# Sparse attention of sampled tokens: five key slots for the loaded halves instead of four

## The diff under test

The region of its own gets a third key slot (13 slots in all instead of 12); the ring keeps two. Key slots are handed out round robin in each region, so that a load in the own region now waits for the third half before it there, not the second. Room for it comes from `pair_score`, which becomes a view of the tile `o`.

```diff
-        rest = sb("keys_values", [P, 12, CHUNK_PAGES, GROUPS * HD])
+        rest = sb("keys_values", [P, 13, CHUNK_PAGES, GROUPS * HD])
         V_SLOTS = 16
         ring_turns = (0, 3, 5, 8, 11, 13)
...
-            key_slot = used[at_ring] % 2
+            key_slots = 2 if at_ring else 3
+            key_slot = used[at_ring] % key_slots
             used[at_ring] += 1
             before = ring_turns if at_ring else [x for x in range(V_SLOTS) if x not in ring_turns]
-            slots.append((region, at_ring, key_slot, 2 + list(before).index(v)))
+            slots.append((region, at_ring, key_slot, key_slots + list(before).index(v)))
...
-        pair_score = sb("pair_score", [P, PAIRS, 2 * CMP_BLOCKS // 2])
...
         o = sb("o", [P, 2, HD])
+        pair_score = o[:].rearrange("p a d -> p (a d)").rearrange("p (t n) -> p t n", t=PAIRS)
...
-                nc.vector.tensor_reduce(pair_score[:], small_ps[:].rearrange("p (t n c) -> p t n c", t=PAIRS, c=2),
+                nc.vector.tensor_reduce(pair_score, small_ps[:].rearrange("p (t n c) -> p t n c", t=PAIRS, c=2),
```

## The computation

```python
past_rows = cache_nsa_kv[j][page_table].reshape(bs, past, 4, NSA_KV_HEADS, HEAD_DIM)
rows_all = jnp.concatenate([past_rows, rows_new.astype(past_rows.dtype)], axis=1)
...
score = jnp.where(forced, FORCED_SCORE, ps)          # ps: compressed-block probabilities, summed
top_val, top_idx = lax.top_k(score, n_top)
ks = jnp.pad(rms_norm(rows[:, :, 2], g_k[1]), ...)   # keys are normalised before the scores
vs = jnp.pad(rows[:, :, 3], ...)
...
s = einsum(qb, kg) * scale + bias
p = masked_softmax(s, valid[:, :, None])
o_sel = einsum(p, vg)
o = gt[:, :, 0] * o_cmp + gt[:, :, 1] * o_sel + gt[:, :, 2] * o_win
```

## Baseline

| what | value |
|---|---|
| median of 3 runs | 3810.02 us (3807.48 to 3811.71) |
| profiled execution: time, span | 3808.96 us, 3806.7 us |
| first and last load of a half's cached keys issued into the own region | 971.8 and 1170.8 us |
| GpSimd's first and last scaling of keys in the own region | 982.4 and 1193.1 us |
| stretch 1060 to 1090 us: PE, DVE, ACT, POOL busy | 20.62, 16.85, 17.43, 11.37 us of 30 |
| a load of 256 KB (a quarter of a half), issue to landing, median | 3.5 us |
| ScalarE's square of one half's keys | 1.05 us |

### One profiled run, no edit

One profiled execution on the slowest core, in us unless ns is written; L12 is line 12 of the kernel. 1 busy time (PEld: TensorE's weight loads), 2 busy tenths in 40 slices (PEclk: granted clock), 3 DMA queues, 4 the chain that ended last, 5 costly groups with the idle time before them and its releaser, 6 DMA issues. The chain is left out here.

```text
span 3806.7 us, 57145 instructions
## 1 busy us (share of the span) xinstructions
PE 3392.8 (89%) x23817; PEld 3088.4 (81%) x23817; DVE 1639.3 (43%) x1879; ACT 1274.9 (33%) x1363; POOL 208.7 (5%) x131
## 2 busy tenths in 40 slices
PE   7799999676577999999999999889759999999999
PEld 5699999354244999999999999863239999999999
DVE  4543334444544354333443354344544543334433
ACT  3432323123455243333333333230143433333322
POOL 0000000002231000000000000043010000000000
PEclk9899999656787999999999999957779999999999
DMA  4545352302554545454544444203245454445454
GB/s 143 185 159 173 117 158 92 117 1 89 166 188 142 164 149 164 146 166 155 166 154 164 160 155 165 85 1 112 100 144 166 144 165 150 165 160 164 148 166 136
DMA packets 317204, 537.06 MB, mean 141 GB/s; under 512 B 18213, under 2 KB 115455, under 8 KB 316040
## 3 DMA queue, kind: packets, MB, share of 16 engines
q1 hardware_dynamic: 316376, 529.70, 42.3%
q10 hardware_dynamic: 624, 4.46, 0.3%
HBM read 517.23 MB, written 25.19 MB: 142 GB/s over the span
## 5 line engine op out<-in xcount | busy, mean ns | idle before, releaser
L468 DVE TENSOR_TENSOR project_weights_low<-ring,project_weights_high 128x2048 fp32r<-128x2048 f32 x344 | 788.5, 2292 | 1203.0 <-ACT project_weights_high L403 1203.0
L403 ACT ACTIVATE project_weights_high<-ring 128x2048 fp32r<-128x2048 f32 x344 | 658.6, 1915 | 1264.3 <-PE project_banks L333 1264.2
L331 PE MATMUL project_banks<-high,project_weights_high 128*128 128x288 f32 x2560 | 763.3, 298 | 44.9 <-DVE project_weights_low L458 41.0
L332 PE MATMUL project_banks<-low,project_weights_high 128*128 128x288 f32 x2560 | 761.4, 297 | 0.0
L333 PE MATMUL project_banks<-high,project_weights_low 128*128 128x288 f32 x2560 | 761.2, 297 | 0.0
L331 PE MATMUL project_banks<-up_high,project_weights_high 128*128 128x288 f32 x2048 | 609.8, 298 | 27.5 <-DVE project_weights_low L458 27.5
L332 PE MATMUL project_banks<-up_low,project_weights_high 128*128 128x288 f32 x2048 | 608.7, 297 | 0.0
L333 PE MATMUL project_banks<-up_high,project_weights_low 128*128 128x288 f32 x2048 | 608.5, 297 | 0.0
L331 PEld LDWEIGHTS project_banks<-high,project_weights_high 128*128 128x128 f32 x2560 | 488.1, 191 | 47.3 <-DVE project_weights_low L458 42.6
L332 PEld LDWEIGHTS project_banks<-low,project_weights_high 128*128 128x128 f32 x2560 | 487.8, 191 | 0.0
L333 PEld LDWEIGHTS project_banks<-high,project_weights_low 128*128 128x128 f32 x2560 | 486.6, 190 | 0.0
(11 more groups left out here) (422 smaller groups left out, 3347.2 us busy)
## 6 DMA issues: line engine op xcount, KB each, us to landing
ring<-in_w_up_dram SPq DMA_DIRECT2D x128, 1024.0 KB, 5.2
ring<-in_w_down_dram SPq DMA_DIRECT2D x128, 1024.0 KB, 5.1
ring<-in_gla_w_in_dram SPq DMA_DIRECT2D x40, 1024.0 KB, 5.0
h<-in_cache_nsa_kv_dram SPq DMA_DIRECT2D x256, 128.0 KB, 2.2
ring<-in_w_out_dram SPq DMA_DIRECT2D x32, 1024.0 KB, 5.1
ring<-in_nsa_w_in_dram SPq DMA_DIRECT2D x28, 1024.0 KB, 5.0
sp_keys_values<-in_cache_nsa_kv_dram SPq DMA_DIRECT2D x80, 256.0 KB, 3.5
ring<-in_w_mem_kv_dram SPq DMA_DIRECT2D x16, 1024.0 KB, 5.8
```

The lines of the kernel that those rows point to most:

```text
L331: nc.tensor.matmul(bank, w_high, moving_high[:, kt], start=(kt == 0), stop=False)
L332: nc.tensor.matmul(bank, w_high, moving_low[:, kt], start=False, stop=False)
L403: nc.scalar.activation(weights_high[:, c % 2], g.ring[:, c % RING], ACT.Copy).then_inc(rounded, 1)
L468: nc.vector.tensor_tensor(weights_low[:, c % 2], g.ring[:, c % RING], weights_high[:, c % 2].bitcast(F32), ALU.subtract).then_inc(split, 1)
```

## Timing with the edit

The kernel needs nearly the same time, 0.21% less.

| | before | after |
|---|---|---|
| median of 10 runs each | 3807.78 us (3805.27 to 3814.05) | 3799.57 us (3796.89 to 3805.42) |
| profiled execution: time, span | 3808.96 us, 3806.7 us | 3801.69 us, 3799.4 us |

The ratio is 0.9979, with a 95% interval of 0.9969 to 0.9988: 8.2 us less, where 3 were forecast.

A forecast was written before the change was run, and what follows sets the result against it. From 970 to 1210 us the prediction saw a latency chain over four engines, none full. Of the squares' waits it counted 3.2 us as leaving the path: 3 us off 3810, so 3807 us, range 3800 to 3812 us.

The forecast's parts named there:

- the one named: SyncE's queue, 970 to 1210 us: a third slot removes most of the 45.4 and 18.5 us waited for turned keys.
- that the gain acts at ScalarE's squares: 970 to 1210 us: a load matters only where ScalarE's square waits for it; 4.5 us in five squares, 3.2 in three.
- that nothing is added: All engines: no work is added; `pair_score` in `o` is written and read on VectorE long before `o` is first used.
- halves 7, 17 and 28: Squares on ScalarE that waited 0.55, 0.81 and 1.88 us; loads now a tick earlier, 3.2 us off.
- halves 10, 12 and 20: Waits under 1 us each, falling where VectorE was still busy with a chunk's scores, so they give little.
- The collisions: Earlier loads delay one another or move scalings onto VectorE's copies: to 3814 us; chance of slower by over 0.2%, 0.05.
- halves 26 and 36: Loads held by the 16 value slots, so they start as before and keep their waits, the longest 1.7 us.
- six microseconds were the most: Whole change: at most some 6 us off if the hidden waits count in full.

## Looking back

### Why the prediction was wrong

It had 3 us off, within 0.2%; measured were 8.2 us (ratio 0.9979, 0.9969 to 0.9988) and, in a second comparison, 5.3 us (0.9983, 0.9974 to 0.9992). A half is the keys and values of one chunk of one sequence; the 40 halves are numbered 0 to 39 in the order of their loads.

**The main cause is the one named: loads that no longer wait for a turned key slot land before ScalarE squares their keys.** From half 2 on those squares waited 7.73, 5.40, 8.94 and 3.15 us for data in four runs with the old waits (two of the kernel before, two of the new memory with every old wait put back), and 0 in both runs of the kernel after. Their stage, from the first to the last scaling of keys, took 214.53, 208.81, 212.49 and 209.26 us, 211.3 on average; after, it took 205.49 and 205.50. That is 5.8 us, with single runs from 3.3 to 9.0. Counted from the scaling of half 6 on, up to which no square but those of halves 0 and 1 had waited for data in any of them, those four stages were 8.70, 4.58, 8.26 and 3.43 us longer than the kernel after's 168.96 us: 6.2 us on average, where the waits were 6.3. With the new memory and all old waits the time was that of the kernel before (3808.56 us, 0.9997, 0.9988 to 1.0006), 3.6 us above the kernel after in the same comparison, so the moved `pair_score` and the larger tile by themselves gave no gain that could be told from none.

**Right: that the gain acts at ScalarE's squares, and that nothing is added.** At halves 7, 17 and 28, whose waits the prediction counted with 3.2 us, the profile after gained 0.66 + 0.92 + 1.98 = 3.56 us; at halves 10, 12 and 20, which it counted at little, nothing (0.00 to 0.01 us). That the sizes fit so well is in part luck: in a second run of the kernel before, the squares of halves 7, 17 and 28 waited 0.42, 0.33 and 0 us. The collisions that the prediction named as the way to a slower kernel did not show: after, no square from half 2 on waited for a load.

**Wrong: that halves 26 and 36 "start as before" and "keep their waits".** This is the step that failed, a term of the sum put at nothing: the prediction took the wait for a value slot as the one that ended last there. It did not end last: before, the load of half 36 waited 9.0 us for its value slot and 1.8 us more for the turned keys of half 33, and half 26 waited 7.4 and 2.5 us. TensorE turns half 33, and for half 26 half 23, only behind the multiplication that frees the value slot, so the key wait was the last one. With the third key slot it is gone, the squares of halves 26 and 36, which had waited 0.95 and 1.69 us for data, wait no more, and of the 9.04 us by which the two profiled stages differ 1.80 lie at halves 25 to 27 and 3.65 at 35 to 37. Not all of that is these two loads. At halves 25 and 35, whose squares waited for no data in either run, 0.58 and 0.48 us were gained; and half 35, whose keys ScalarE copies just before it squares half 37, was turned in 1.82 us before, at a granted clock of 0.58, and in 1.09 us after, at 1.00. With the old waits put back at 26 and 36 alone, halves 26, 27 and 37 waited 0.53, 0.87 and 1.41 us for data again, and no other from half 2 on; the time was 3807.85 us (0.9990, 0.9981 to 0.9999), 2.9 us above the kernel after. Halves 27 and 37 take the ring, whose waits the edit left alone: SyncE issues in order, so one late wait makes the load behind it late as well. The Trainium skill (DMA: Bandwidth & Descriptors, Anatomy of one DMA, a section on DMAs that GpSimd issues) says that DMA engines do not wait on semaphores, and that any wait happens on the issuing sequencer before dispatch; the 0.87 us at half 27, whose load SyncE issued, agree with that.

**Unsafe: that six microseconds were the most.** The waits for data in one trace were taken as the size of the effect. In that trace they came to 7.73 us from half 2 on, 2.64 us of them at halves 26 and 36, and they vary from run to run by more than the change was forecast to bring: 3.15 to 8.94 us with the same waits in the program. Whether the gain in time is above six is not shown, for 8.2 us has an interval of 4.6 to 11.8 us and 5.3 us one of 3.0 to 9.9. The range of 3800 to 3812 us was too narrow for such waits, and its lower end missed the first median by 0.4 us.

What stays open is how the gain divides. With all old waits but those at 26 and 36 the time was 3805.56 us (0.9989, 0.9979 to 0.9998), 0.6 us above the kernel after, which cannot be told from the 3807.85 us with only those two. The stages, 210.29 us with all but those two and 208.36 us with only them, point the other way, and come from one trace each, where the same program varied by 3 to 6 us.

### What to carry to other kernels

Where a load waits for two things, ask which of the two ends last at each place, and read it in a narrow stretch of the queue's waits: a list that says "waited 9.0 us for values" does not say that nothing was waited for behind it. In a queue that issues in order, a slot short in one region also delays loads into the other (here by 0.87 us at half 27). The size of a gain that is a sum of small waits for transfers should be taken from several traces, for their sum varied here from 3.15 to 8.94 us without any change in the waits.

### What the hardware showed that was not expected

The granted clock of TensorE differs between two runs of the same program at the same instruction, and moves the stage by over a microsecond. From 1004 to 1014 us of the first run of the kernel before, the row of the stretch (length, busy us of PE, PEld, DVE, ACT and POOL, granted clock, DMA share, GB/s), half 4's turn in TensorE's timeline and half 6's scaling in GpSimd's are

```profile
1004.00:1014.00 10.00, 7.20 (x30) 3.76 (x30) 5.28 (x10) 4.62 (x8) 3.79 (x2) 0.67 0.38 116
...
1008.17 1.97 PE L1754 MATMUL sp_k_ps<-ident,sp_keys_values 128*128 128x128 f32 x8 [2.80 <-POOL sp_keys_values L1715]
...
1015.47 1.89 POOL L1715 TENSOR_TENSOR sp_keys_values<-sp_keys_values,sp_ss 128x1024 f32<-128x1024 f32 x1 [3.56 <-DVE sp_ss L1976]
```

and of its second run

```profile
1004.00:1014.00 10.00, 5.11 (x32) 2.86 (x31) 6.62 (x11) 4.61 (x8) 3.79 (x2) 0.97 0.49 144
...
1009.60 1.09 PE L1754 MATMUL sp_k_ps<-ident,sp_keys_values 128*128 128x128 f32 x8 [3.17 <-POOL sp_keys_values L1715]
...
1015.31 1.89 POOL L1715 TENSOR_TENSOR sp_keys_values<-sp_keys_values,sp_ss 128x1024 f32<-128x1024 f32 x1 [1.97 <-DVE sp_ss L1976]
```

The same eight turns took 1.97 us at the lower level of 1.2 GHz (granted clock 0.50 in these 1.97 us) and 1.09 us at 2.4 GHz (1.00 in these 1.09 us), after idle times of 2.80 and 3.17 us in which TensorE waited for GpSimd. Up to the scaling of half 5 the two runs had kept the same distances from their first scaling (978.60 and 980.04 us) within 0.02 us, and no square from half 2 to half 6 waited for data in either; at half 6 the second run was 1.60 us ahead. All eight traces of this case fit: half 6 was scaled 36.87 us after the first scaling in the two where halves 4 and 5 were both turned in 1.97 us, 36.53 and 36.54 us in the two of the kernel after, where half 4 alone was, and 35.27 or 35.28 us in the four where both took 1.09 us. The Trainium skill (TensorE: Matmul & The Clock Gate, What's actually happening) describes a gate that lets through half or all pulses of a 2.4 GHz clock, set by how busy the engine has lately been; the two durations agree with two levels. In this stage TensorE works in short bursts between waits, and the level that a burst meets is not the same in every run; no run here shows what decides it.
